# Four small loads moved from SyncE's queue to GpSimd's queue, and from ahead of weight block 3 to behind the first block's matmuls

## Chip, cores, metric

One NeuronCore of a Trainium2 chip runs the whole program in one launch. The metric is the device time of that launch in microseconds (us). Lower is better.

## What is computed

A sequence of 256 tokens with 1024 channels goes through two model blocks in float32. Only the beginning matters here:

```python
# first_block
x = x + 0.5 * swiglu(rms_norm(x, ffn1_norm), wg, wu, wd)     # D_FF = 2816: ffn1
x = x + hybrid_mixer(rms_norm(x, mix_norm), positions, rel_bias, ...)
x = x + 0.5 * swiglu(...)                                    # ffn2
# in hybrid_mixer, differential attention with 4 heads:
rel  = positions[:, None, :] - pblk[:, :, None]
bias = rel_bias[t5_bidirectional_bucket(rel)]                # 32 buckets
s    = q @ k.T * scale + bias
```

The second model block (gated MLP with a spatial mix, then chunked attention) comes behind it and isn't touched.

## The kernel before

**Weights.** All weights are cut into blocks of 1 MB (128 partitions x 2048 float32), numbered in the order of use in `BLOCKS`: block 0 is gate 0 of ffn1, 1 is up 0, 2 is gate 1, 3 is up 1, 4 is down 0, 5 is gate 2, 6 is up 2, 7 is down 1, and so on. SyncE (SP) issues one DMA a block (`load_block`, L277) into one of four buffers `RAW[n % 4]`. ScalarE (ACT) rounds each block to its high part (`hi`, L320, instruction at L325) and VectorE (DVE) subtracts it from the block to get the low part (`lo`, L327, instruction at L330). TensorE (PE) multiplies with both parts. The first two blocks are the exception: for speed at the start, `first_block` (L511, instruction at L515) multiplies the raw values, and blocks 0 and 1 come in halves.

**Buffers.** Block n waits for `lo` of block n - 4. Blocks 4 and 5 wait for `S["used"] >= 1` as well, that is, for PE's last `first_block` call on block 0 (L283). SP issues in program order, so whatever stands in its queue ahead of a block delays it.

**The bias.** ffn1 hides work for the attention that comes later: the relative position bias for all pairs of tokens is built as a sum of 31 step functions. Its inputs are four small loads: the positions along the free axis in all partitions (L2518), the positions of the token in each partition (L2520, elements of 4 bytes), the table of 32 x 4 biases (L2522) and the 31 steps (L2524). Together they count `S["bias_pos"]` to 64. `bias_prepare` (L1726, DVE instructions L1731 to L1763) waits for that count, computes the relative positions and the rises, and stands in DVE's program behind `lo` of block 4 and ahead of `h_lo` of the first h (L1666). The first down projection (`contract`, matmuls at L452) needs `h_lo`. Then ACT makes signs and products (`bias_sign`, L1779 to L1796), DVE adds heads 0 to 2 (`bias_sum`, L1803 to L1819) and GpSimd (POOL) adds head 3 (`pool_bias`, L2473, instruction at L2480).

**GpSimd's program.** It writes the identity matrix and a constant, takes the two powers for the first norm (`power`, L1062), and then enters `pool_bias`. Later it takes further powers and issues DMAs of its own for the second model block (L2483, L2489, L2493, L2590).

**VectorE's order in iteration 0 and 1** (`dve_ffn`, L1917): `lo` of block 3, h of iteration 0 (L1956, L1958), `lo` of block 4, `bias_prepare`, `h_lo` of iteration 0, `lo` of block 5, the first step of the bias (L1816), h of iteration 1 (L1952), `lo` of block 6, and so on. The first sum that PE waits for in iteration 2 is at L1845.

Of the kernel before, what the change touches and what calls it, by code (L numbers as in the profile page):

```python
# [8 lines left out]
P = 128  # L9
TOK = 256  # L10
NT = TOK // P
# [21 lines left out]
NSTEP = len(STEPS)  # L33
# [59 lines left out]
def rows_done(g, t, half=1):  # L93
    return 2 * UNITS.index((g, t)) + half + 1
# [64 lines left out]
def build(nc, T, out):  # L159
# [3 lines left out]
    with ctx:  # L163
# [3 lines left out]
        def at(name, cols, dt, offset):  # L167
            return nc.alloc_sbuf_tensor_at(name, [P, cols], dt, offset=offset)
# [52 lines left out]
        STAB = at("step_table", NSTEP * 5, f32, a0 + 39 * KB)  # L221
        RBI = at("rel_bias", 32 * HEADS1, f32, a0 + 39 * KB + 704)
        POS = at("positions", 3 * TOK + 8, i32, a0 + 40 * KB + 256)
# [25 lines left out]
        S = {n: ctx.enter_context(nc.semaphore("s_" + n)) for n in SEMS}  # L249
        full = [ctx.enter_context(nc.semaphore(f"s_full{s}")) for s in range(NRAW)]  # L250

        def v3(ap, a):
            return ap.rearrange("p (a c) -> p a c", a=a)
# [41 lines left out]
        def load_half(sp, n, half):  # L295

            w, j = COLS[BLOCKS[n][:2]]
            rows = slice(4 * half, 4 * half + 4)
            sp.dma_start(v3(RAW[n][:, :], KD)[:, rows, :], cols_of(w, j + BLOCKS[n][2])[:, rows, :]).then_inc(
                full[n] if half else S[f"first{n}"], 16)  # L300
# [48 lines left out]
        def load_x(engine, t, c):  # L349
            engine.dma_start(X[:, t * D + c * 512:t * D + (c + 1) * 512],  # L350
                             T["x"][0, t * P:(t + 1) * P, c * 512:(c + 1) * 512]).then_inc(S[f"x_in{t}{c}"], 16)
# [5 lines left out]
        def load_gain(sp, n):  # L357
            w = T[GAINS[n]]
            w = w if len(w.shape) == 1 else w[0]
            if n > 1:  # L360
                sp.wait_ge(S["xn"], rows_done(n - 2, 1))
            sp.dma_start(GAIN[n % 2][:, :], w.partition_broadcast(P)).then_inc(S[f"gain{n % 2}"], 16)
# [699 lines left out]
        def power(pool, what):  # L1062
            c, w = RS_COL[what]
            pool.wait_ge(S["var"], RS_ORDER.index(what) + 1)
            pool.tensor_tensor(ST[:, c:c + w], ST[:, c:c + w], HALF[:, 0:w], ALU.pow).then_inc(S["rsqrt"], 1)
# [1407 lines left out]
        def pool_bias(pool):  # L2473

            for s in range(1, NSTEP):
                pool.wait_ge(S["bias_prod"], s + 1)
                pool.wait_ge(S["lo"], AFTER_LO[s])
                if s > 1:
                    pool.wait_ge(S["bias_acc"], s - 1)
                pool.tensor_tensor(B1_OF[:, :, 3, :], B1_OF[:, :, 3, :], v3(PROD[s % 2], NT), ALU.add).then_inc(S["bias_acc"], 1)  # L2480
# [4 lines left out]
        def load_w_s_early(pool):  # L2485

            pool.wait_ge(S["lo"], NTH["ffn2", "gate", 2] + 1)
            ws = T["a_w_s_2"][0].rearrange("h t s -> t h s")
            pool.dma_start(v3(WS_E[:, :], 2 * EARLY), ws[:, 0:2 * EARLY, :]).then_inc(S["e_ws"], 16)  # L2489

        def load_w_s(pool, i):
            ws = T["a_w_s_2"][0].rearrange("(n h) t s -> t n h s", h=2)
            pool.dma_start(v3(WS[:, :], 2), ws[:, i, :, :]).then_inc(S["a_ws"], 16)  # L2493

        def store(engine, t, c):
            rows_out = out[0].rearrange("(t p) (n c) -> t n p c", p=P, n=2)
            engine.dma_start(rows_out[t, c], XN[:, half_row(t, c)]).then_inc(S["out_done"], 16)
# [10 lines left out]
        @block.sync  # L2508
        def _(sp):
            load_x(sp, 0, 0)  # L2510
            load_half(sp, 0, 0)
            load_half(sp, 0, 1)
            load_x(sp, 1, 0)
            load_x(sp, 1, 1)
            load_half(sp, 1, 0)
            load_half(sp, 1, 1)
            load_block(sp, 2)
            sp.dma_start(POS[:, 0:TOK], T["positions"][0].partition_broadcast(P),  # L2518
                         allow_slow_non_contiguous=True).then_inc(S["bias_pos"], 16)
            sp.dma_start(POS[:, 3 * TOK:3 * TOK + NT], T["positions"][0].rearrange("(t p) -> p t", p=P),  # L2520
                         allow_slow_non_contiguous=True).then_inc(S["bias_pos"], 16)
            sp.dma_start(RBI[:, :], T["rel_bias"].rearrange("b h -> (b h)").partition_broadcast(P),  # L2522
                         allow_slow_non_contiguous=True).then_inc(S["bias_pos"], 16)
            sp.dma_start(STAB[:, 4 * NSTEP:5 * NSTEP], T["steps"].partition_broadcast(P),  # L2524
                         allow_slow_non_contiguous=True).then_inc(S["bias_pos"], 16)
            load_block(sp, 3)
            for n in range(LEAD + 1, NB):
                b = BLOCKS[n - LEAD]
                if b == ("ffn1", "gate", 3):

                    load_gain(sp, 1)
                    for m, name in enumerate(("lambda_q1", "lambda_k1", "lambda_q2", "lambda_k2")):
                        sp.dma_start(LQ[:, m * DH:(m + 1) * DH], T[name][0].partition_broadcast(P)).then_inc(S["const_in"], 16)
                    sp.dma_start(SUBG[:, :], T["subln_g"][0].partition_broadcast(P)).then_inc(S["const_in"], 16)
                    sp.dma_start(CC[:, :], T["dft_ch"]).then_inc(S["const_in"], 16)
                    sp.dma_start(v3(CS[:, :], NT), T["dft_tok"]).then_inc(S["const_in"], 16)
                elif b == ("gates", "ga", 0):
                    load_gain(sp, 2)
                elif b == ("ffn2", "gate", 0):
                    load_gain(sp, 3)  # L2540
                elif b == ("ffn2", "gate", 1):
                    load_gain(sp, 4)
                elif b == ("gmlp", "z", 0):
                    load_gain(sp, 5)
                    load_gain(sp, 6)
                load_block(sp, n)
            load_gain(sp, 7)
            sp.wait_ge(S["xn"], rows_done(7, 0, 0))
            store(sp, 0, 0)
            sp.wait_ge(S["xn"], rows_done(7, 0, 1))  # L2550
            store(sp, 0, 1)
            for q in range(2):
                sp.wait_ge(S["end_q"], q + 1)
                store_quarter(sp, q)
            sp.wait_ge(S["out_done"], 5 * 16)

        @block.gpsimd
        def _(pool):
            pool.memset(IDENT[:, :], 0.0).then_inc(S["ident"], 1)
            pool.memset(HALF[:, :], -0.5).then_inc(S["half"], 1)  # L2560
            pool.wait_ge(S["ident"], 1)
            pool.affine_select(out=IDENT[:, :], in_=IDENT[:, :], compare_op=ALU.not_equal, fill=1.0, base=0,
                               pattern=[[-1, P]], channel_multiplier=1).then_inc(S["ident"], 1)
            pool.wait_ge(S["half"], 1)
            power(pool, ("norm", 0, 0))
            power(pool, ("norm", 0, 1))
            pool_bias(pool)
            for what in RS_ORDER[2:RS_ORDER.index(("first", 0))]:
                power(pool, what)
            load_w_s_early(pool)  # L2570
            for t in range(NT):
                power_first(pool, t)
                power(pool, ("pair", t))
            pool.wait_ge(S["res"], 12)
            load_ln_params(pool, 0)
            load_ln_params(pool, 1)
            load_w_s(pool, EARLY)
            power(pool, ("ln",))
            for i in range(7):
                if i >= EARLY:  # L2580
                    pool.wait_ge(S["a_wt_ps"], i - EARLY + 1)
                    load_w_s(pool, i + 1)
                if i < 6:
                    pool.wait_ge(S["a_zu"], i + 1)
                    load_ln_params(pool, i + 2)
            power(pool, ("norm", 5, 0))
            power(pool, ("norm", 5, 1))
            pool.wait_ge(S["res"], 16)
            src = bass.AP(T["b_rel_bias_2"].tensor, P + 1, [[1, P], [NREL2, HEADS2], [1, TOK]])
            pool.dma_start(v3(HB[:, :], HEADS2), src).then_inc(S["b_hb"], 16)  # L2590
            power(pool, ("norm", 7, 0))
            pool.wait_ge(S["res"], 16 + 3)
            pool.wait_ge(S["gain1"], 16 * 4)
            pool.tensor_tensor(XN[:, half_row(1, 0)], X[:, half_row(1, 0)], GAIN[1][:, 0:512], ALU.mult).then_inc(S["end_xg"], 1)
            power(pool, ("norm", 7, 1))
# [99 lines left out]
```

## Time and profile before

| | us |
|---|---|
| median of 3 runs | 859.17 |
| lowest, highest | 859.08, 861.71 |
| the profiled execution | 861.73 |
| its span, first to last instruction | 859.8 |

| engine | busy us | share |
|---|---|---|
| PE (matmul) | 850.5 | 99% |
| DVE | 640.7 | 75% |
| ACT | 526.2 | 61% |
| POOL | 61.3 | 7% |

The granted TensorE clock was 0.998 of full over the span. The page gives busy time by engine, the state of the DMA queues, the chain of work that ended last, and groups of like instructions. In this kernel PE is busy nearly always, so the places to read are the few in which PE sat idle, and what ended each of them.

### The profile page before, as it was taken

The numbers are of one execution on the slowest core, as the hardware profiler recorded it, in microseconds if no ns is written. First come the engines' busy times: TensorE is split into PE (matmuls) and PEld (weight loads), VectorE is DVE, ScalarE is ACT, GpSimd is POOL, SyncE is SP. The second block draws the span as 40 slices with busy tenths as digits, with TensorE's granted clock in tenths as the row PEclk, the third lists the DMA queues.
The fourth block names the chain that finished last, engine by engine and source line by source line (L and its number), as shares of the span: only waits on it lengthen the run. The fifth ranks groups of instructions, "written<-read, shape, count | busy, mean of one in ns | idle before, by whom it ended". The sixth has DMA issues, their size and how long they took to land.

```text
span 859.8 us, 12037 instructions
## 1 busy us (share of the span) xinstructions
PE 850.5 (99%) x4791; PEld 739.2 (86%) x4791; DVE 640.7 (75%) x798; ACT 526.2 (61%) x740; POOL 61.3 (7%) x68
## 2 busy tenths in 40 slices
PE   9999999999999999999999999999999999999997
PEld 8888888888889998888888888888888898888885
DVE  5899999987698656765466468759777677777873
ACT  6677787856575544653454457548666665576772
POOL 0022232310000000000000000100000001000001
PEclk9999999999999999999999999999999999999999
DMA  8886555554643655566456546686656655853501
GB/s 276 276 290 196 196 195 185 181 174 151 217 147 125 219 183 185 172 228 233 151 169 231 188 147 196 202 278 217 218 186 207 217 170 170 263 178 106 184 1 50
DMA packets 124183, 162.47 MB, mean 189 GB/s; under 512 B 3928, under 2 KB 111200, under 8 KB 124128
## 3 DMA queue, kind: packets, MB, share of 16 engines
q1 hardware_dynamic: 122320, 154.89, 54.2%
q0 software_dynamic: 1504, 6.29, 2.3%
q8 instruction: 38, 0.62, 0.3%
q10 hardware_dynamic: 304, 0.53, 0.2%
q14 instruction: 17, 0.14, 0.1%
HBM read 160.65 MB, written 1.05 MB: 188 GB/s over the span
## 4 chain that ended last, share of the span: by engine, by line
PE 96%; DVE 2%; DMA 1%; issue 0%; ACT 0%; POOL 0%; POOLq 0%; DVEq 0%; SPq 0%
PE pAcc L452 23%; PE pG L396 9%; PE pU L396 9%; PE pAcc L396 7%; PE pR L396 5%; PE pG L399 5%; PE pU L399 4%; PE pM L396 4%; PE pAcc L399 3%; PE pR L399 2%; PE pAcc L430 2%; PE pAcc L432 2%; PE pAcc L431 2%; PE pM L399 2%; DMA raw<-in_ffn_wd 1%; PE pG L515 1%
## 5 line engine op out<-in xcount | busy, mean ns | idle before, releaser
L330 DVE TENSOR_TENSOR lo<-raw,hi 128x2048 fp32r<-128x2048 f32 x131 | 298.3, 2287 | 54.9 <-ACT hi L325 54.9
L325 ACT ACTIVATE hi<-raw 128x2048 fp32r<-128x2048 f32 x140 | 265.6, 1907 | 21.3 <-PE pAcc L432 5.8
L396 PE MATMUL pG<-xT,hi 128*128 128x512 f32 x336 | 83.8, 391 | 0.7 <-DVE stage_a L1845 0.7
L396 PE MATMUL pU<-xT,hi 128*128 128x512 f32 x320 | 80.2, 392 | 0.0
L452 PE MATMUL pAcc<-hi,h_hi 128*128 128x512 f32 x240 | 74.9, 393 | 1.0 <-DVE h_lo L1666 1.0
L452 PE MATMUL pAcc<-lo,h_hi 128*128 128x512 f32 x240 | 74.2, 390 | 0.0
L396 PEld LDWEIGHTS pG<-xT,hi 128*128 128x128 f32 x336 | 62.1, 188 | 13.9 <-DVE lo L330 0.9
L452 PE MATMUL pAcc<-hi,h_lo 128*128 128x512 f32 x240 | 74.0, 389 | 0.0
L1141 ACT ACTIVATE h_hi<-h 128x512 fp32r<-128x512 f32 x28 | 17.7, 633 | 79.7 <-PE pAcc L452 73.9
L396 PEld LDWEIGHTS pU<-xT,hi 128*128 128x128 f32 x320 | 57.5, 189 | 10.3
L1666 DVE TENSOR_TENSOR h_lo<-h,h_hi 128x512 fp32r<-128x512 f32 x28 | 19.3, 688 | 46.1 <-ACT h_hi L1141 46.1
L452 PEld LDWEIGHTS pAcc<-lo,h_hi 128*128 128x128 f32 x240 | 45.1, 188 | 9.7
L452 PEld LDWEIGHTS pAcc<-hi,h_lo 128*128 128x128 f32 x240 | 45.1, 188 | 9.7
L396 PE MATMUL pAcc<-xT,hi 128*128 128x512 f32 x200 | 50.5, 394 | 0.0
L452 PEld LDWEIGHTS pAcc<-hi,h_hi 128*128 128x128 f32 x240 | 43.1, 189 | 8.3 <-issue 1.2
L399 PEld LDWEIGHTS pG<-xT,lo 128*128 128x128 f32 x336 | 45.8, 190 | 3.3
L2480 POOL TENSOR_TENSOR bias<-bias,bias_step 128x512 f32<-128x512 f32 x29 | 38.4, 1324 | 131.0 <-DVE lo L330 130.5
L399 PE MATMUL pG<-xT,lo 128*128 128x256 f32 x336 | 46.8, 282 | 0.0
L399 PEld LDWEIGHTS pU<-xT,lo 128*128 128x128 f32 x320 | 43.7, 190 | 3.1
L399 PE MATMUL pU<-xT,lo 128*128 128x256 f32 x320 | 44.6, 282 | 0.0
L396 PE MATMUL pR<-xT,hi 128*128 128x512 f32 x176 | 44.1, 392 | 0.0
L396 PEld LDWEIGHTS pAcc<-xT,hi 128*128 128x128 f32 x200 | 35.9, 189 | 6.4
(521 smaller groups left out, 1649.2 us busy)
## 6 DMA issues: line engine op xcount, KB each, us to landing
raw<-in_a_w_in SPq DMA_DIRECT2D x24, 1024.0 KB, 5.4
raw<-in_ffn_wd SPq DMA_DIRECT2D x22, 1024.0 KB, 5.4
raw<-in_ffn_wg SPq DMA_DIRECT2D x21, 1024.0 KB, 5.3
raw<-in_ffn_wu SPq DMA_DIRECT2D x21, 1024.0 KB, 6.0
raw<-in_w_in SPq DMA_DIRECT2D x16, 1024.0 KB, 5.5
raw<-in_a_w_out SPq DMA_DIRECT2D x8, 1024.0 KB, 4.9
raw<-in_w_kv SPq DMA_DIRECT2D x8, 1024.0 KB, 5.4
raw<-in_b_w_qz SPq DMA_DIRECT2D x8, 1024.0 KB, 5.4
```

Of the source, the lines that this page charges most:

```text
L325: act.activation(HI[n % NHL][:, :], RAW[n % NRAW][:, :], ACT.Copy).then_inc(S["hi"], 1)
L330: dve.tensor_tensor(LO[n % NHL][:, :], RAW[n % NRAW][:, :], HI[n % NHL][:, :].bitcast(f32), ALU.subtract).then_inc(S["lo"], 1)
L396: pe.matmul(v3(bank[:, :], 2), wh[:, k, w], x4[:, :, k, :], start=(k == 0), stop=False, skip_group_check=True)
L399: end = pe.matmul(bank[:, 0:TOK], wl[:, k, w], x4[:, 0, k, :], start=False, stop=(k == KD - 1), skip_group_check=True)
L430: pe.matmul(o, xh, wh[:, :, k, :], start=(k == 0), stop=False)
L431: pe.matmul(o, xh, wl[:, :, k, :], start=False, stop=False)
L432: end = pe.matmul(o, xl, wh[:, :, k, :], start=False, stop=(k == KD - 1))
L452: end = pe.matmul(ACC[2 * t + c][:, :], a, w[:, r, c * 512:(c + 1) * 512], start=(i == 0 and r == 0 and m == 0), stop=False, skip_group_ch ...
L515: end = pe.matmul(bank[:, t * BC:(t + 1) * BC], XTF[:, t * D + k * P:t * D + (k + 1) * P], v3(RAW[n][:, :], KD)[:, k, :], start=(k == 0), ...
L1141: act.activation(h_parts(ph, i)[0][:, :], H[:, :], ACT.Copy).then_inc(S["hh"], 1)
L1666: dve.tensor_tensor(b[:, :], src[:, :], a[:, :].bitcast(f32), ALU.subtract).then_inc(S["hl"], 1)
L2480: pool.tensor_tensor(B1_OF[:, :, 3, :], B1_OF[:, :, 3, :], v3(PROD[s % 2], NT), ALU.add).then_inc(S["bias_acc"], 1)
```

## The change

SP no longer issues the four small loads between block 2 and block 3. GpSimd issues them in the same order through a new function, after its two powers and ahead of `pool_bias`. It first waits until PE has ended the last `first_block` on block 0 (`used` >= 1), the same event that SP waits for ahead of block 4. The destinations, the sizes, the semaphore and `bias_prepare` are the same.

```diff
+        def load_bias_inputs(pool):
+
+            pool.wait_ge(S["used"], 1)
+            pool.dma_start(POS[:, 0:TOK], T["positions"][0].partition_broadcast(P),
+                           allow_slow_non_contiguous=True).then_inc(S["bias_pos"], 16)
+            pool.dma_start(POS[:, 3 * TOK:3 * TOK + NT], T["positions"][0].rearrange("(t p) -> p t", p=P),
+                           allow_slow_non_contiguous=True).then_inc(S["bias_pos"], 16)
+            pool.dma_start(RBI[:, :], T["rel_bias"].rearrange("b h -> (b h)").partition_broadcast(P),
+                           allow_slow_non_contiguous=True).then_inc(S["bias_pos"], 16)
+            pool.dma_start(STAB[:, 4 * NSTEP:5 * NSTEP], T["steps"].partition_broadcast(P),
+                           allow_slow_non_contiguous=True).then_inc(S["bias_pos"], 16)
@@ @block.sync
             load_block(sp, 2)
-            sp.dma_start(POS[:, 0:TOK], ...).then_inc(S["bias_pos"], 16)
-            sp.dma_start(POS[:, 3 * TOK:3 * TOK + NT], ...).then_inc(S["bias_pos"], 16)
-            sp.dma_start(RBI[:, :], ...).then_inc(S["bias_pos"], 16)
-            sp.dma_start(STAB[:, 4 * NSTEP:5 * NSTEP], ...).then_inc(S["bias_pos"], 16)
             load_block(sp, 3)
@@ @block.gpsimd
             power(pool, ("norm", 0, 0))
             power(pool, ("norm", 0, 1))
+            load_bias_inputs(pool)
             pool_bias(pool)
```

## Rows read from the trace of the kernel before

**Rows 1.** The page, busy us (share of the span) and instructions of each engine.

```profile
PE 850.5 (99%) x4791; PEld 739.2 (86%) x4791; DVE 640.7 (75%) x798; ACT 526.2 (61%) x740; POOL 61.3 (7%) x68
```

**Rows 2.** Waits of PE, whole span: us in total, times, longest us.

```profile
PE pAcc L509 <- POOL ident L2562: 1.5, 1, 1.5
PE pAcc L452 <- DVE h_lo L1666: 1.0, 1, 1.0
PE pG L396 <- DVE stage_a L1845: 0.7, 1, 0.7
PE pG L515 <- DVE xT_first L1107: 0.3, 1, 0.3
```

**Rows 3.** Timeline of PE, 14 to 50 us: start, us, engine, line, operation, count, [idle before].

```profile
34.46 0.70 PE L452 MATMUL pAcc<-hi,h_hi 128*128 128x512 f32 x2 [1.00 <-DVE h_lo L1666]
...
46.47 2.08 PE L396 MATMUL pG<-xT,hi 128*128 128x512 f32 x8 [0.75 <-DVE stage_a L1845]
```

**Rows 4.** Chain that ended last, 18 to 47 us: start, us, what.

```profile
18.75 7.65 DMA raw<-in_ffn_wd
...
26.42 1.92 ACT hi L325
...
28.36 2.29 DVE lo L330
30.66 0.20 DVE positions L1731
...
33.72 0.59 DVE h_lo L1666
```

**Rows 5.** Timeline of SP, 0 to 60 us: its DMA issues.

```profile
5.23 3.54 SPq L2518 DMA_DIRECT2D positions<-in_positions  x1
...
10.76 0.43 SPq L293 DMA_DIRECT2D raw<-in_ffn_wu  x1
18.75 0.38 SPq L290 DMA_DIRECT2D raw<-in_ffn_wd  x1
```

**Rows 6.** Stretches: us, busy us of PE, PEld, DVE, ACT, POOL, clock, DMA share, GB/s.

```profile
14.00:20.00 6.00, 6.00 (x35) 5.46 (x34) 6.00 (x7) 4.96 (x7) 0.00 (x0) 1.00 0.69 219
20.00:24.00 4.00, 4.00 (x36) 4.00 (x35) 2.30 (x2) 1.91 (x1) 0.00 (x0) 1.00 0.92 317
24.00:32.00 8.00, 8.00 (x70) 8.00 (x69) 4.89 (x11) 4.81 (x4) 0.00 (x0) 1.00 1.02 349
```

**Rows 7.** DMA issues, whole span: count, KB each, median us from issue to landing.

```profile
raw<-in_ffn_wd SPq DMA_DIRECT2D x22, 1024.0 KB, 5.4
...
bias<-in_b_rel_bias POOLq DMA_DIRECT2D x1, 2048.0 KB, 11.0
...
ws_early<-in_a_w_s POOLq DMA_DIRECT2D x1, 512.0 KB, 7.6
ws<-in_a_w_s POOLq DMA_DIRECT2D x4, 128.0 KB, 4.4
```

**Rows 8.** Timeline of POOL: start, us, with the DMA issues of its queue.

```profile
41.34 1.30 POOL L2480 TENSOR_TENSOR bias<-bias,bias_step 128x512 f32<-128x512 f32 x1 [29.37 <-DVE lo L330]
...
604.28 0.54 POOL L2483 DMA_DIRECT2D ln_slices<-in_a_par  x1 [5.90 <-DVE mixed L2265]
...
723.61 1.20 POOL L2590 DMA_DIRECT2D bias<-in_b_rel_bias  x1
```

**Rows 9.** Timeline of ACT, 14 to 50 us, with the idle time before each.

```profile
20.36 1.91 ACT L325 ACTIVATE hi<-raw 128x2048 fp32r<-128x2048 f32 x1 [0.82 <-DMA raw<-in_ffn_wu]
...
29.73 1.92 ACT L325 ACTIVATE hi<-raw 128x2048 fp32r<-128x2048 f32 x1 [0.43 <-DMA raw<-in_ffn_wg]
...
33.76 0.72 ACT L1786 ACTIVATE bias_sign<-rel,step_table 128x512 f32<-128x512 f32 x1 [2.11 <-DVE bias_base L1763]
```

**Rows 10.** Timeline of DVE, 14 to 50 us and 604 to 605.5 us.

```profile
18.32 2.28 DVE L330 TENSOR_TENSOR lo<-raw,hi 128x2048 fp32r<-128x2048 f32 x1
...
604.01 0.69 DVE L2268 TENSOR_TENSOR mixed<-mixed,stage_a 128x512 f32<-128x512 f32 x1
```

More of the change, by code:

```diff
@@ L2517, in _ @@
             load_block(sp, 2)
[L2518 to L2525, printed above, removed]
             load_block(sp, 3)
```

## Prediction

> **What bounds the kernel now.** I read the busy times first. PE is busy 850.5 of 859.8 us [rows 1], at nearly the full clock, so the time is PE's work plus its few idle places. The view to read next is therefore the list of PE's waits over the whole span. It has four entries, 1.5, 1.0, 0.7 and 0.3 us, 3.5 us together [rows 2]. The 1.5 is the identity matrix at the very start, the 0.3 the first transposed rows: neither reads anything that the change touches. The timeline of PE places the other two: 1.00 us at 34.46, where the first down projection waits for `h_lo`, and 0.75 us at 46.47, where the second half of iteration 2 waits for a sum at L1845 [rows 3]. From 47 us on PE waits for nothing that the list shows. So a shorter start can bring at most 1.00 + 0.75 = 1.75 us, 0.2% of the time, unless it changes PE's own work, which it doesn't. A later start has no such limit: PE has no slack, and each us that it idles more is lost.
>
> What sets the two idle places? The chain of work shows it. Block 4 (`in_ffn_wd`) is issued at 18.75, right when PE releases it, and lands 7.65 us later, at 26.40. ACT's `hi` follows at 26.42, DVE's `lo` at 28.36 and ends at 30.66. `bias_prepare` runs from 30.66, 3.06 us, and `h_lo` starts at 33.72 [rows 4]. Behind it DVE has a tight program up to the sum at L1845. Hence both idle places are the tail of one chain that starts with the landing of block 4. If it lands x us earlier and nothing else comes late, PE gets back x, up to 1.75 us. If it lands y us later, PE loses y.
>
> **The change part by part.**
>
> **1. SP loses four issues ahead of block 3.** They start at 5.23, and block 3 is issued at 10.76 [rows 5]: it moves 5.53 us forward. Most of that is the first issue, 3.54 us for 128 KB, so SP was held up there by something other than the size, as I read it by the 4 MB in front of it in the queues; block 3 may be held the same way and still be ahead by the rest, 5.53 - 3.54 = 1.99 us. What does an earlier block 3 bring by itself? ACT waited 0.82 us for it, and began at 20.36 [rows 9]; that wait can go. But PE is busy without a break until 33.46 [rows 3], and ACT and DVE are then idle until block 4 lands, so the 0.82 us are worth nothing on the path. What matters is whether block 3 and the small loads still stood in the way of block 4.
>
> **2. The DMA queues between 14 and 24 us.** In 14 to 20 us they moved 219 GB/s at a share of 0.69, in 24 to 32 us 349 GB/s at 1.02 [rows 6]. That is 6 x 219 = 1.31 MB, which at 349 would have taken 3.77 us: 2.23 us were lost in the stretch in which the small loads are served. Block 3 landed just before 20.36 [rows 9], 1.6 us after block 4's issue. Without the small loads ahead of it block 3 would be through by some 18 us, and block 4 would find empty queues. The 22 loads of this kind take 5.4 us in the median [rows 7]; with that, block 4 lands at 18.75 + 5.4 = 24.15 rather than 26.40, 2.25 us earlier.
>
> **3. GpSimd gains a wait, and four issues at 18.7 us.** Nothing that is queued behind them is needed soon: the next instruction of POOL is the addition at 41.34, for which it had waited 29.37 us [rows 8]. GpSimd's own issues took between 0.54 and 1.20 us [rows 8], so four take 2.2 to 4.8 us. I take 0.7, nearer to the lower row since these loads have few bytes: the last one is issued at 18.7 + 3 x 0.7 = 20.8. From issue to landing such loads took 4.4 (four of 128 KB), 7.6 and 11.0 us (2 MB) [rows 7]. Ours are 128 KB and less, but three blocks are in the queues at that moment; I take 7.6: the last lands at 28.4. The bounds are 18.7 + 3 x 0.54 + 4.4 = 24.7 and 18.7 + 3 x 1.20 + 11.0 = 33.3. DVE asks for them at 30.66 [rows 4], or at 29.5 if the chain moves up by 1.15 as below. So the cover is about 1.1 us by the values I take, 6 us at best, and absent at worst.
>
> **4. The same small loads now travel beside block 4.** The trace of before has no such case. They cost between nothing (in 24 to 32 us the queues are full anyway, and the bytes are 0.2 MB) and the 2.23 us that they cost in 14 to 20 us. I take the middle, 1.1 us: they interleave with block 4 rather than stand in front of it, but the elements of 4 bytes are the same. Block 4 then lands at 18.75 + 5.4 + 1.1 = 25.25, so x = 1.15 us. With the ends x is 2.25 (capped to 1.75) and 0.02.
>
> **5. Blocks 5 and 6** come behind, later by up to the same 1.1 to 2.23 us. Block 5 was waited for by ACT for 0.43 us at 29.73, but ACT then idled 2.11 us at 33.76 [rows 9], so a delay of up to 2.1 us is covered; if `bias_prepare` moves forward by x the cover is 1 us instead, and DVE needs block 5's high part only behind `h_lo`. I cost it at nothing.
>
> A page speaks against part 3. The row shows DVE in a `lo` from 18.32 to 20.60, just when GpSimd would issue, and elsewhere GpSimd's issue at 604.28 took 0.54 us beside a TENSOR_TENSOR of DVE with both inputs in SBUF [rows 8, 10]. The Trainium skill (SBUF — State Buffer, section "SBUF: two separate sides") warns that DMAs issued from GpSimd can look blocked by DVE, since GpSimd cannot write descriptors while DVE holds the port pair that they share; by its section on who interferes with whom that goes for two-port modes, which a `tensor_tensor` does not have. By that exception, and by the row at 604.28, the sum stays as it is.
>
> **The rivals.** (a) *The transfer of block 4 is late for another reason*: its 7.65 us aren't queueing behind block 3, and it lands at 26.4 again, half a us either way. For it: in 20 to 24 us the queues moved 317 GB/s x 4 us = 1.27 MB [rows 6], more than block 4 itself, and still it landed at 26.4, so its end doesn't simply follow from the bytes ahead of it. Against it: the median of 5.4. Time: 859.2, between 858.7 and 859.7. That the change doesn't do what it says (block 3 gets through no sooner, since SP is held up by full queues) gives the same time and is counted here.
>
> (b) *The bias inputs become the late ones.* If the last of the four lands after 30.66, DVE stands in `bias_prepare` with `h_lo` behind it, and PE waits for that. It decides from a landing at 30.66 on, 12 us after the release. By the slowest rows it is 33.3, 2.6 us late: 861.8. If in addition GpSimd can't issue while DVE is in `lo` until 20.60, the last lands at 20.6 + 3.6 + 11.0 = 35.2, 4.5 us late: 863.7. That is also what the port rule would make of the time if it held for this instruction. Against it: the 11.0 us are those of 2 MB, and no load under 0.5 MB is near it. A weaker form belongs here: the small loads delay block 4 by the whole 2.23 us and more than the empty queue gives back, for a loss of up to 1.5 us, 860.7.
>
> (c) *All of the two idle places goes*, and iteration 1 to 3 gain a little more that PE's waits don't list; 2.6 us or more would be needed to see it. PE's list of waits [rows 2] speaks against it.
>
> **How the numbers follow.** The profiled execution took 861.73 us, of which the span is 859.8 and 1.9 lie around it; it is 2.56 above the median of the runs, 859.17, which the gain is set against, as the chain is the same in each. Forecast: 861.73 - 1.15 = 860.6 against the profiled execution's own time, 859.17 - 1.15 = 858.0 against the median; with its ends 857.4 to 859.1. Chances: forecast 0.42; (a) 0.31; (b) 0.20, of which 0.10 above 0.3%; (c) 0.05; the remaining 0.02 I leave unnamed. About 0.3%, 2.6 us, is what a measurement of this kernel can tell from no change. So faster by more has 0.05, slower by more 0.10, within it 0.85. For the range I take the forecast with its cap and a small margin for what the median scatters, 857.2, and go up through (a) into the weak form of (b), 860.9; left out are the late landings of (b), most of (c) and the unnamed rest, under 2 in 10.
>
> **What would show it.** In the changed kernel's profile: SP issues block 3 before 9 us; the stretch of 14 to 18 us moves over 300 GB/s (part 2); ACT's `hi` of block 4 starts at some 25.3 rather than 26.42 (parts 2 and 4; at 26.4 it is rival (a)); DVE's L1731 follows `lo` without idle time (if it waits for the positions it is rival (b)); PE's wait at L452 is gone and the one at L1845 is 0.6 us (a gain of 1.15 leaves 0.60). The span of one execution can't decide it, as the runs scatter by more than the gain; the starts of the first 47 us can. The prediction is wrong if PE idles over 1.75 us at these two places, or anywhere else.

## The result, and the profile after

The changed kernel takes 861.33 us in the median of 14 runs, the kernel before 859.66 us in 14 runs beside it. The ratio is 1.0015, with a 95% interval of 1.0008 to 1.0022: slower by 0.15%, some 1.3 to 1.7 us. That is within the 0.3% of "no change", but it is clear of its own interval, it has the other sign than the forecast of 858.0 us, and it lies outside the range of 857.2 to 860.9 us.

The profiled execution took 862.04 us with a span of 860.2. PE's waits, whole span (us in total, times, longest), are those of [rows 2] again, the one at L452 0.3 us longer:

```profile
PE pAcc L509 <- POOL ident L2566: 1.5, 1, 1.5
PE pAcc L452 <- DVE h_lo L1666: 1.3, 1, 1.3
PE pG L396 <- DVE stage_a L1845: 0.7, 1, 0.7
PE pG L515 <- DVE xT_first L1107: 0.4, 1, 0.4
```

The chain in 18 to 47 us (start, us, what) is that of [rows 4], 0.3 us later from its first link on: block 4 took 7.96 us, where the forecast had 5.4 + 1.1:

```profile
18.74 7.96 DMA raw<-in_ffn_wd
26.72 1.93 ACT hi L325
28.67 2.29 DVE lo L330
30.96 0.20 DVE positions L1731
...
34.03 0.59 DVE h_lo L1666
```

The queues of SP and POOL (start, us, engine, line) show that the change did what it says. Block 3 is issued at 5.22 rather than 10.76 [rows 5]; GpSimd issues from 18.96 on, at 0.57 to 0.75 us each:

```profile
5.22 4.07 SPq L293 DMA_DIRECT2D raw<-in_ffn_wu  x1
18.74 0.37 SPq L290 DMA_DIRECT2D raw<-in_ffn_wd  x1
```
```profile
18.96 0.75 POOL L2494 DMA_DIRECT2D positions<-in_positions  x1 [6.99 <-PE pG L515]
19.71 0.73 POOL L2496 DMA_DIRECT2D positions<-in_positions  x1
20.41 0.59 POOL L2498 DMA_DIRECT2D rel_bias<-in_rel_bias  x1
20.98 0.57 POOL L2500 DMA_DIRECT2D step_table<-in_steps  x1
```

And the stretches (the last two columns are DMA share and GB/s) show the hole that I had counted on:

```profile
14.00:16.00 2.00, 2.00 (x11) 1.77 (x10) 2.00 (x4) 1.99 (x4) 0.00 (x0) 1.00 1.10 349
16.00:18.00 2.00, 2.00 (x11) 1.77 (x10) 2.00 (x4) 2.00 (x2) 0.00 (x0) 1.00 0.51 164
18.00:20.00 2.00, 2.00 (x17) 1.92 (x16) 2.00 (x2) 1.44 (x4) 1.04 (x2) 1.00 0.32 39
```

The queues ran empty ahead of block 4, and it landed no sooner for it. But a cost of 0.3 us in one execution isn't the 1.7 us between the medians. The profile after, alone, doesn't explain the result: that was the first thing to settle.

### The profile page after: what moved, and what is told of

Its sections match the earlier page's. It is cut to its first block, busy times and chain, and to the rows that moved or that the text cites. A ratio compares the mean times of both kernels' runs of the same rounds, so it can differ in the third digit from the quotient of the medians.

```text
span 860.2 us, 12037 instructions
## 1 busy us (share of the span) xinstructions
PE 850.4 (99%) x4791; PEld 739.1 (86%) x4791; DVE 641.0 (75%) x798; ACT 525.8 (61%) x740; POOL 63.7 (7%) x72
## 4 chain that ended last, share of the span: by engine, by line
PE 96%; DVE 2%; DMA 1%; issue 0%; ACT 0%; POOL 0%; POOLq 0%; DVEq 0%; SPq 0%
PE pAcc L452 23%; PE pG L396 9%; PE pU L396 9%; PE pAcc L396 7%; PE pR L396 5%; PE pG L399 5%; PE pU L399 4%; PE pM L396 4%; PE pAcc L399 3%; PE pR L399 2%; PE pAcc L430 2%; PE pAcc L432 2%; PE pAcc L431 2%; PE pM L399 2%; DMA raw<-in_ffn_wd 1%; PE pG L515 1%
## 5 line engine op out<-in xcount | busy, mean ns | idle before, releaser
L452 PE MATMUL pAcc<-hi,h_hi 128*128 128x512 f32 x240 | 74.9, 393 | 1.3 <-DVE h_lo L1666 1.3
L452 PE MATMUL pAcc<-lo,h_hi 128*128 128x512 f32 x240 | 74.2, 390 | 0.0
L452 PE MATMUL pAcc<-hi,h_lo 128*128 128x512 f32 x240 | 74.0, 389 | 0.0
L452 PEld LDWEIGHTS pAcc<-lo,h_hi 128*128 128x128 f32 x240 | 45.1, 188 | 9.7
L452 PEld LDWEIGHTS pAcc<-hi,h_lo 128*128 128x128 f32 x240 | 45.1, 188 | 9.7
L452 PEld LDWEIGHTS pAcc<-hi,h_hi 128*128 128x128 f32 x240 | 43.1, 189 | 8.6 <-issue 1.5
```

The source lines that it names most:

```text
L452: end = pe.matmul(ACC[2 * t + c][:, :], a, w[:, r, c * 512:(c + 1) * 512], start=(i == 0 and r == 0 and m == 0), stop=False, skip_group_ch ...
```

## The experiments

### Looking again at both kernels

One execution is one draw. Of the 14 runs of before eight lie at 859.1 to 859.8 and six above them, from 860.5 to 861.8, three of these at 861.6 to 861.8. The execution read for the prediction, 861.73 us, was among the slowest. So both kernels were run again, unchanged.

> The kernel before, once more. Its 14 runs lay in two groups, 9 of them from 859.1 to 859.8 us and 4 near 861.7, and the execution whose profile was read belongs to the upper group. Theory A (block 4's landing varies between executions, and the lower group is the one in which it lands well ahead of 26.4 us): the two groups come again, and if this profile is of the lower group, its block 4 lands before 25 us and PE's waits at L452 and L1845 are near 0. Theory B (the groups have nothing to do with the start): a profile of the lower group shows block 4 landing at 26.4 and both waits as before.

> The changed kernel, once more. 13 of its 14 runs lay from 860.9 to 862.0 us. Theory A: the change takes the lower group away, because four loads beside block 4 either hold block 4 back in every execution or, where it lands early, come last themselves: this profile shows block 4 at 26 us or later, or DVE waiting at L1731 for the positions. Theory B: a cost elsewhere than in the first 47 us of about 1.3 us, with the start as in the first profile.

Measured: `before_again` 859.62 us in the median of 11 runs (859.11 to 861.95), `after_again` 861.32 (860.2 to 861.49), ratio 1.0016 (1.0007 to 1.0024) to 35 runs of before. In this profile of before (span 858.1) block 4 took 6.0 us, PE has no wait at L452 and 0.3 us at L1845. DVE's timeline in 24 to 36 us (start, us, ..., [idle before]):

```profile
26.68 2.29 DVE L330 TENSOR_TENSOR lo<-raw,hi 128x2048 fp32r<-128x2048 f32 x1 [1.01 <-ACT hi L325]
28.89 0.28 DVE L1731 TENSOR_SCALAR positions<-positions 128x256 int32<-128x256 int32 x1
31.95 0.68 DVE L1666 TENSOR_TENSOR h_lo<-pM,h_hi 128x512 fp32r<-128x512 f32 x1
```

In the new profile of the changed kernel (span 859.4) block 4 is earlier still. ACT starts on it at 23.74, and DVE has its low part at 27.98. Then it stands:

```profile
25.69 2.29 DVE L330 TENSOR_TENSOR lo<-raw,hi 128x2048 fp32r<-128x2048 f32 x1 [1.30 <-ACT hi L325]
30.17 0.29 DVE L1731 TENSOR_SCALAR positions<-positions 128x256 int32<-128x256 int32 x1 [2.19 <-DMA step_table<-in_steps]
33.24 0.69 DVE L1666 TENSOR_TENSOR h_lo<-pM,h_hi 128x512 fp32r<-128x512 f32 x1
```

Its chain names the load, 9.15 us from issue to landing:

```profile
21.00 9.15 DMA step_table<-in_steps
```

Theory A holds so far: block 4's landing varies between executions of one kernel, and in this execution of the changed kernel an early one is of no use, since the last bias input lands at 30.15.

### Is it the small loads, or block 4's own landing?

`no_loads`: zeros are written in place of the loads.

```diff
             pool.wait_ge(S["used"], 1)
-            pool.dma_start(POS[:, 0:TOK], ...).then_inc(S["bias_pos"], 16)
+            pool.memset(POS[:, 0:TOK], 0).then_inc(S["bias_pos"], 1)
             # the other three in the same way; bias_prepare waits for 4 rather than 64
```

> The changed kernel, but GpSimd writes zeros into the four destinations at the same point in place of loading them, so the bias of the first attention is left out of the result. The queues hold nothing beside blocks 4 to 6. If the small loads beside block 4 are the cost, this is at the lower group of before or under it, 857.5 to 859.6 us, with block 4 landed near 24.2. If block 4 is late for another reason (rival a of the prediction), it lands near 26.4 again and the time is that of the upper group, 861.0 to 861.7.

Measured: 859.53 us in the median (12 runs, 858.94 to 862.04), ratio 1.000 (0.9991 to 1.0009). Block 3 is as early here as in the changed kernel, and only the loads are gone: they are the cost, within the 0.8 us of the interval. By what path they cost it is another question, as they can be late themselves or make others late. Yet in the profiled execution (862.04 us, span 860.1) block 4 landed late again, with no small load anywhere and block 3 long through:

```profile
18.75 7.92 DMA raw<-in_ffn_wd
...
26.70 1.92 ACT hi L325
```

So block 4 can be late without small loads and without a late block 3, and both of the outcomes that I had held apart came true, in different executions: the median of the one, the profile of the other.

### One part alone: block 3 ahead, no load in GpSimd's queue

```diff
@@ @block.sync
             load_block(sp, 2)
+            load_block(sp, 3)
             sp.dma_start(POS[:, 0:TOK], ...)      # and the other three
-            load_block(sp, 3)
```

> One part of the change alone: block 3 goes ahead of the four loads, which stay in SyncE's queue, behind block 3 and ahead of block 4's wait. Block 3 lands near 17.5 us, the four by 20 us. If an earlier block 3 is worth something, this is faster than before by up to 1 us. If only what is beside or just ahead of block 4 counts, the four loads end about when block 4 starts and the time is that of before within 0.5 us. In no theory does it reach the changed kernel's loss of 1.3 us, since no load is in GpSimd's queue.

Measured: 860.79 us (11 runs, 858.94 to 861.75), ratio 1.0008 (0.9999 to 1.0017): unclear. Six of the 11 runs lie at 860.8 to 861.75 and the other five under 859.9, so the median is 1.3 us above that of the 35 runs beside it (859.48). I had said that this kernel would not reach such a loss; the interval holds 1 and doesn't exclude one. An earlier block 3 by itself isn't it, as `no_loads` has that too, at 859.53. In the profile ACT starts on block 4 at 25.64 and DVE doesn't wait at L1731 (29.80, span 859.1).

### Earlier, later, and in another queue

`pool_early` takes GpSimd's wait away, so that it issues right behind its two powers, at 11.93 us. `pool_late` makes it wait longer. `sp_behind_4` issues the four from SP, at 19.16, behind block 4 and ahead of block 5.

```diff
 # pool_early
-            pool.wait_ge(S["used"], 1)
 # pool_late
-            pool.wait_ge(S["used"], 1)
+            pool.wait_ge(S["used"], 2)
 # sp_behind_4, in the loop of @block.sync
                 load_block(sp, n)
+                if n == 4:
+                    sp.dma_start(POS[:, 0:TOK], ...)      # and the other three
```

> The changed kernel without GpSimd's wait for the first block: it issues the four loads behind its two powers, at 12 us. In the second profile of the changed kernel block 4 had landed by 23.7 us and DVE was ready for the positions at 27.98, but the last of the four landed at 30.15. If that late landing is the cost, then with the loads 6.5 us earlier the last lands by about 21 us, DVE doesn't wait at L1731, and the time is that of before, 859.5 us within 0.5. If GpSimd's queue itself is the cost, whenever it is used, it stays near 861.3.

Measured: 859.86 us (11 runs), ratio 1.000 (0.9991 to 1.0009). GpSimd's queue as such costs nothing.

> The changed kernel with GpSimd waiting for the second weight block's matmuls instead of the first's, 2.6 us later, at some 21.3 us: more of the suspected wait. If the landing of the bias inputs sets the end, all four land 2.6 us later, the last at 32.1 to 32.8 us, DVE waits at L1731 in every execution, and the time is 861.3 + 2.6 = 863.9 us (863.0 to 864.5). If block 4's own landing were what the loads delay, it would be relieved by them and the time would fall toward 859.5 to 861.

Measured: 864.03 us (5 runs, 863.39 to 865.12), ratio 1.005 (1.0036 to 1.0064). The total is as expected, but not made up as expected. The last of the four landed at 31.5, only 1.35 us later than 30.15 (7.7 us after its issue at 23.85), and DVE started at 31.53. The rest is below, under what was unexpected.

> The four loads in SyncE's queue, behind block 4 and ahead of block 5: about the same moment as in the changed kernel (19.2 us), but another queue, in which they stand in front of blocks 5 and 6 rather than beside them. If what counts is that they share the DMA engines with blocks 4 to 6 through GpSimd's queue, they land by 27 us here, before DVE asks for them, and the time is that of before, 859.5 us within 0.6. If the moment alone counts, they land at 29 to 30 us as in the changed kernel and the time is 861.0 to 861.6.

Measured: 860.11 us (11 runs), ratio 1.0002 (0.9994 to 1.0011). At nearly the same moment (19.16 to 21.43) but from SP's queue the four take 5.3, 4.6, 4.7 and 6.1 us from issue to landing; DVE starts on them at 27.66 without a wait. So the moment alone doesn't make them late: it is this moment in GpSimd's queue. There they are under way together with blocks 4 to 6, where here blocks 5 and 6 stand behind them. That this is the reason for the longer landing is my reading; no run separates it. But blocks 5 and 6 pay: ACT's `hi` of block 5 waits for it until 30.60, and DVE's `lo` after `h_lo` then stands for 1.15 us:

```profile
27.66 0.28 DVE L1731 TENSOR_SCALAR positions<-positions 128x256 int32<-128x256 int32 x1
30.71 0.68 DVE L1666 TENSOR_TENSOR h_lo<-pM,h_hi 128x512 fp32r<-128x512 f32 x1
32.55 2.29 DVE L330 TENSOR_TENSOR lo<-raw,hi 128x2048 fp32r<-128x2048 f32 x1 [1.15 <-ACT hi L325]
```

### Taking the inputs out of the chain, and putting more behind them

Both kernels below move one call on DVE; the first starts from the kernel before, the second from the changed one.

```diff
-                if i < NF - 1:
-                    lo(dve, n + 1 + LEAD)
                 if bias and i == 0:
                     bias_prepare(dve)
+                if i < NF - 1:
+                    lo(dve, n + 1 + LEAD)
```

> The kernel before, loads and all, with one edit on DVE: bias_prepare goes ahead of the low part of block 4 instead of behind it. DVE sat idle there (1.0 to 3.0 us in the profiles, waiting for block 4's high part), and the bias inputs have been in place since 18 us. If the chain from block 4's landing through bias_prepare to h_lo sets both idle places of PE, they shrink to at most 0.3 us together in either group of executions: the two groups fall together at a span near 857.9 us, 859.2 to 859.8 in the worst case and 857.7 to 858.2 in the best of it, with a median of 858.0, 1.5 us under before. If the groups come from elsewhere, two groups 2.2 us apart remain.

Measured: 859.49 us (11 runs), ratio 0.9993 (0.9984 to 1.0002). The upper group is gone, as expected: all 11 runs lie from 859.01 to 859.9. The 1.5 us in the median didn't come. I had costed the edit from the profiles with PE's waits in them, the same mistake as in the prediction: the executions that make up the median hardly have these waits. The profile (span 857.1) has PE with no wait but at the very start.

> The changed kernel, with bias_prepare ahead of the low part of block 4 on DVE. The bias inputs land at 29.5 to 30.2 us, and now the low part of block 4 (2.2 us) stands behind them too: h_lo starts at 30.2 + 3.06 + 2.2 = 35.4 rather than 33.3 us, PE waits 2.0 us longer at L452 (2.6 to 3.4 us), and if the low clock comes with such a wait, 1.9 us on top. 863.3 without it, 865.2 with it. If the late inputs weren't the cause of the changed kernel's loss, this edit would do what it does on the kernel before: nothing, or a gain.

Measured: 863.23 us (4 runs, 862.68 to 864.24), ratio 1.0045 (1.0028 to 1.0062). The same edit, worth nothing or a little on the kernel before, costs 1.9 us on the changed one, because here DVE stands in front of the late inputs with `lo` behind them:

```profile
29.28 0.29 DVE L1731 TENSOR_SCALAR positions<-positions 128x256 int32<-128x256 int32 x1 [4.89 <-DMA step_table<-in_steps]
32.34 2.29 DVE L330 TENSOR_TENSOR lo<-raw,hi 128x2048 fp32r<-128x2048 f32 x1
34.55 0.68 DVE L1666 TENSOR_TENSOR h_lo<-pM,h_hi 128x512 fp32r<-128x512 f32 x1
```

PE waited 1.9 us at L452 in the profiled execution, under my 2.6 to 3.4, as the inputs landed at 29.3 rather than 30.2. The sum I had given, 863.3 without the low clock, was met.

### Does the start account for all of it?

> A third look into an execution of the kernel before. In the two so far block 4 landed at 26.40 (span 859.8) and at 24.7 us (858.1), and everything from 50 us on took the same 806.3 us. By the theory that the start sets the spread, this one obeys the same sum: the span is the start of DVE's L1731 plus 829.2, to within 0.2 us, as long as L1731 starts at 28.9 or later.

> A third look into an execution of the changed kernel. The start of DVE's L1731 is the later of two events: low part of block 4 ready, or last bias input landed. The second was at 29.49 and 30.15 us so far, so L1731 starts at 29.4 us or later whenever block 4 lands, and the span is that start plus 829.2 us, to within 0.2 us: 858.6 or more.

> The kernel before. Most of its runs lie at 859.1 to 859.9 us, and the three executions looked into so far took 861.7, 860.0 and 861.6. By the start theory an execution at 859.5 (span 857.6) has DVE's L1731 start at 28.4 and block 4 landed near 24.2 us.

> The same again. If block 4's landing didn't vary with the time, an execution at 859.5 would show it at 26.4, and PE's two waits of 1.7 us together.

> The same again: whatever its time, span minus start of L1731 is 829.3 us within 0.2, unless L1731 starts ahead of 28.4 us.

Measured, together with the earlier profiles (left out are `pool_late`, `sp_behind_4` and the two kernels of `prep_first`, in which something else lies between this start and the end):

| execution | us | ACT starts on block 4 | DVE's wait at L1731 | start of L1731 | span | span - start |
|---|---|---|---|---|---|---|
| before, first | 861.73 | 26.42 | 0 | 30.57 | 859.8 | 829.2 |
| before_third | 861.64 | 26.34 | 0 | 30.50 | 859.8 | 829.3 |
| before_look6 | 860.24 | 24.96 | 0 | 29.12 | 858.3 | 829.2 |
| before_again | 860.02 | 24.74 | 0 | 28.89 | 858.1 | 829.2 |
| before_look4 | 859.87 | 24.56 | 0 | 28.72 | 858.0 | 829.3 |
| before_look5 | 859.49 | 23.89 | 0 | 28.05 | 857.6 | 829.5 |
| after, first | 862.04 | 26.72 | 0 | 30.88 | 860.2 | 829.3 |
| after_again | 861.32 | 23.74 | 2.19 | 30.17 | 859.4 | 829.2 |
| after_third | 861.48 | 23.45 | 2.58 | 30.27 | 859.6 | 829.3 |
| no_loads | 862.04 | 26.70 | 0 | 30.86 | 860.1 | 829.2 |
| sp_behind_3 | 860.97 | 25.64 | 0 | 29.80 | 859.1 | 829.3 |
| pool_early | 860.64 | 25.30 | 0 | 29.46 | 858.7 | 829.2 |

Eleven of the twelve have the same difference within 0.1 us, over five kernels that differ only in the start. The twelfth, `before_look5`, is the execution nearest to the median of before, and the one that was missing: block 4 took 5.1 us, PE's list of waits has a single entry,

```profile
PE pAcc L509 <- POOL ident L2562: 1.5, 1, 1.5
```

and in this one execution the start at 28.05 brought no more than one at 28.4 would have. (What is left then is when PE's first matmuls begin. `prep_first` has no such wait either and its block 4 was released at 18.25 rather than 18.74; both spans, 857.1 and 857.6, end 838.9 us behind the release. The fastest runs of before, with spans of 857.0 to 857.2, may be of that kind; none was profiled.)

So the medians fit the account. The changed kernel's median of 861.33 is a span of 859.4, as 1.9 us lie around it, and so a start at 30.2. (Two of its 25 runs have a span of 858.3, a start near 29.1 by this sum and earlier than I had expected; neither was profiled.) That of before, 859.66, is a span of 857.8, a start near 28.5, where block 4's usual landing puts it.

But the inputs are not the only thing that is late in the changed kernel. Block 5 lands at 31.0, 31.7 and 31.7 us in its three executions, and at 27.5 to 29.7 in the six of before. ACT's `hi` of block 5, in `before_again` and then in `after_again`:

```profile
28.36 1.91 ACT L325 ACTIVATE hi<-raw 128x2048 fp32r<-128x2048 f32 x1
31.73 1.92 ACT L325 ACTIVATE hi<-raw 128x2048 fp32r<-128x2048 f32 x1 [3.26 <-DMA raw<-in_ffn_wg]
```

The second ends at 33.65, only 0.2 us before DVE takes up `lo` of block 5, at 33.84 behind `h_lo`; in `after_third` it is 0.3 us. And that `lo` is the better mark: the span is its start plus 825.6 us, within 0.1, in 13 of all 17 profiled executions. `sp_behind_4` (32.55 and 858.2) and `prep_first_after` (35.15 and 860.8) are among them, which the sum from L1731 misses by 1.2 and 2.2 us. So in `after_again` and `after_third` two late things stand nearly level. DVE's wait at L1731 is the one that ends last, but with the inputs alone in time, block 5 would have held DVE's `lo` until 33.6, and the gain would have been some 0.2 to 0.3 us (an estimate from these rows). The four loads cost their 1.7 us by both ways at once; `no_loads` takes both away, and no run of the changed kernel takes away only one.

## Why the prediction was wrong

**What bounds the kernel: right.** The chain from block 4's landing to `h_lo`, and one for one from there to the end, is what the table shows, over 2.5 us of starts.

**The baseline: wrong, and this is the step that took the gain away.** The gain was set against the median of the runs, "as the chain is the same in each". It wasn't. The profiled execution stood 2.56 us above the median of the runs [the table of times], and that was the very 7.65 us of block 4 in [rows 4] that I wanted to take away. Most of the gain was already there in the usual execution of before: in the four that took 859.5 to 860.2 us block 4 landed at 23.9 to 24.9, where the forecast for after had 25.25. With the median of 5.4 us in [rows 7], which I used for the time after, it could have been suspected for the time before. Without a gain there would have been no change; the loss comes from parts 3 and 5.

**Part 1 and 2, block 3 and the hole: right in what happened, wrong in what it does.** Block 3 had landed by 18.3 us (20.3 before) and the queues stood nearly empty; block 4 took 7.96 us all the same in the first profile, 7.92 us in `no_loads`. Rival (a), late "for another reason", is what those executions show. The 2.25 us by which empty queues were to bring block 4 forward were shown by no run.

**Part 3, the landing of the bias inputs: the term that was mis-sized.** Issued from 18.96 at 0.57 to 0.75 us each (I had 18.7 and 0.7), so that part is right. The last took 8.5, 9.15 and 9.8 us to land in the three executions, where I took 7.6: 29.5 to 30.25 rather than 28.4. And DVE asks not at 29.5 but at 28.0 and 27.7 in the two that lie near the median. A cover of 1.1 us was in truth a wait of 2.2 and 2.6 us. A nearer row was there: in the trace of before these same four loads took 9.7, 6.4, 6.7 and 7.4 us from SP's queue, behind blocks in full queues. Rival (b) was the mechanism, with its place right; its turning point was put at 30.66, from the same late execution, and its chance of 0.20 came from that. In the three executions the inputs landed ahead of 30.66, so by the rival's own condition they would have cost nothing; in the usual execution they cost from 28.5 on.

**Part 4, block 4 slowed by the small loads beside it: not seen.** In `after_again` and `after_third` ACT starts on it at 23.74 and 23.45, earlier than in any execution of before (in the second it was also issued 0.5 us earlier). The block that the loads make late is the next one.

**Part 5, blocks 5 and 6: put at nothing, and wrong.** I had block 5 later by at most 2.23 us, with 1 to 2.1 us of cover. It lands at 31.0 to 31.7 instead of 27.5 to 29.7, and with that it is within 0.2 to 0.3 us of holding the path by itself. `sp_behind_4` shows its price where the inputs are in time: a wait of 1.15 us on DVE. The cover was also read from the wrong place: not ACT's idle time at 33.76 counts, but when DVE gets to `lo` of block 5.

**The port rule: the exception held.** All four issues of GpSimd took 0.57 to 0.75 us, the first two beside DVE's `lo` from 18.32 to 20.61. The Trainium skill (SBUF — State Buffer, "Who interferes with whom") keeps a `tensor_tensor` out of the two-port modes that would hold them back, and this trace agrees.

**What stays open:** why block 4 takes 5.1 us in one execution and 7.9 in another, issued at 18.74 or 18.75 in both. `no_loads` shows that neither the small loads nor a late block 3 is needed for it; blocks 5 and 6, issued right behind, were in the queue in every run. The landing events in the traces narrow it down: a block's landing counts 16 of them, and 15 of block 4's have come by 23.2 to 23.8 us in all 17 executions. The last one alone comes at any time from 23.2 to 26.7. Open is also why the loads of GpSimd's queue land so late, and block 5 with them. Nor is `prep_first` shown to beat the kernel before: its interval holds 1.

## What to carry to other kernels

Compare the profiled execution's own time with the runs' median before costing anything from its waits: if it stands apart, the wait you mean to remove may be what sets it apart, and the usual execution doesn't have it. A small load that moves later needs its cover measured against the earliest moment at which its reader can ask, not against the one in the trace at hand; and by a landing beside the traffic that it will meet (15 KB took 4.9 us from GpSimd's queue at 14 us, with the queues at 349 GB/s but no new block issued until 18.75, and 8.3 to 9.8 when issued at 20.4 to 21.0 beside three new blocks of 1 MB). What moves beside large loads can make them late as well, so look for the second late thing behind the first: removing one of two brings little. Where PE is the bound, look at what is queued behind a wait: here some 1.7 us on DVE came through to the end of an 860 us kernel undiminished.

## What the runs showed of the hardware that was not expected

**TensorE's clock fell behind a wait of 1.95 us.** In `pool_late` PE waited 1.95 us at L452. It then ran its first matmuls at full clock, and the clock fell to 0.50 of it, 1.2 GHz, for some 3 us (columns: busy of PE, PEld, DVE, ACT, POOL, granted clock, DMA share, GB/s):

```profile
33.00:35.00 2.00, 0.47 (x4) 0.26 (x3) 1.93 (x10) 0.29 (x1) 0.00 (x0) 1.00 1.06 380
35.00:37.00 2.00, 1.59 (x7) 1.32 (x8) 2.00 (x2) 1.97 (x3) 0.00 (x0) 0.95 0.78 259
37.00:39.00 2.00, 2.00 (x6) 1.56 (x5) 2.00 (x4) 1.97 (x3) 0.00 (x0) 0.50 0.33 68
39.00:41.00 2.00, 2.00 (x8) 1.56 (x7) 2.00 (x3) 2.00 (x2) 0.00 (x0) 0.69 0.97 322
```

The contraction of 24 matmuls took 7.35 us, where the later one in the same chain takes 5.47:

```profile
35.41 7.35 PE pAcc L452 x24
...
53.91 5.47 PE pAcc L452 x24
```

> In the profile of this kernel PE waited 1.95 us at L452, its granted clock was then 0.50 in 37 to 39 us and the first contraction took 7.35 us rather than 5.5. If the low clock is what a wait of this length brings, it comes again: clock near 0.50 behind the wait, contraction about 7.3 us, time 863.4 to 865.1. If it was chance, the contraction takes 5.5 us and the time is 861.5 to 862.3.

Measured: 863.66 us. PE waited 2.6 us at L452, the clock was 0.50 in 37 to 39 us again, and the contraction took 7.33 us. In `prep_first_after` PE waited 1.91 us at the same place and the clock stayed at 1.00 through 43 us, and after 1.30 us in the changed kernel it stayed as well. Whether the length of the wait decides it, these four executions can't tell: 1.91 and 1.95 us lie too close together. In `pool_late` PE would have idled 0.7 us at L1845 without it, so the low clock cost less than its 1.9 us in the end: the span is 830.0 us behind the start of L1731, not 829.3, which leaves 0.7 us.

**The slow issue stays with its place in SP's queue.** The first small load's issue took 3.54 us on SP [rows 5]; with block 3 in its place, block 3's issue took 4.07. Over all 17 executions the issue that stands there, 128 KB or 1 MB, took 3.3 to 4.3 us. It was the place, not the load; that the 4 MB ahead of it in the queues are the reason, as the prediction read it, was not tested.
